# All tiles that TensorE turns, issued as products with the unit matrix

## What was changed

Every `pe.transpose` of a data tile becomes a float32 matrix product of the same operands, with the same output, waits and order. The two transposes of a single element (L1763, L1882), which only carry a semaphore, stay.

```diff
+            def turned(out_ap, src, unit):
+
+                return pe.matmul(out_ap, src, unit, start=True, stop=True)
+
...
-                            e = pe.transpose(ps(nm)[:, 256 * k + P * i:256 * k + P * i + P],
+                            e = turned(ps(nm)[:, 256 * k + P * i:256 * k + P * i + P],
                                              src[:, i, P * (2 * g + k):P * (2 * g + k) + P], ident)
...
                     for c in range(2 * (i + 1)):
-                        e = pe.transpose(ps(nm)[:, P * c:P * c + P], scr[:, u % 2, P * c:P * c + P], ident)
+                        e = turned(ps(nm)[:, P * c:P * c + P], scr[:, u % 2, P * c:P * c + P], ident)
...
                     for b in range(4):
-                        e = pe.transpose(ps(nm)[0:CAP, P * b:P * b + P], yT[:, 4 * g + b], ident)
+                        e = turned(ps(nm)[0:CAP, P * b:P * b + P], yT[:, 4 * g + b], ident)
```

More of the change, by code:

```diff
@@ L1666, in _ @@
                         for c in range(4):
-                            e = pe.transpose(ps(nm)[0:HD, P * c:P * c + P], q_of[i][:, HD * (4 * g + c):HD * (4 * g + c) + HD], ident)
+                            e = turned(ps(nm)[0:HD, P * c:P * c + P], q_of[i][:, HD * (4 * g + c):HD * (4 * g + c) + HD], ident)
                         done(nm, e)
@@ L1673, in _ @@
                     for a in range(2):
-                        e = pe.transpose(ps(nm)[:, 256 * i + P * a:256 * i + P * a + P], ca[:, a, P * i:P * i + P], ident)
+                        e = turned(ps(nm)[:, 256 * i + P * a:256 * i + P * a + P], ca[:, a, P * i:P * i + P], ident)
                 done(nm, e)
@@ L1682, in _ @@
                         for i in range(NT):
-                            e = pe.transpose(ps(nm)[0:HD, 256 * b + P * i:256 * b + P * i + P], kn[:, i, b, HD * k:HD * k + HD], ident)
+                            e = turned(ps(nm)[0:HD, 256 * b + P * i:256 * b + P * i + P], kn[:, i, b, HD * k:HD * k + HD], ident)
                     done(nm, e)
@@ L1714, in _ @@
                 for a in range(KVH):
-                    e = pe.transpose(ps(nm)[0:HD, NCMP * a:NCMP * a + NCMP], kcn[:, a], ident[0:NCMP, 0:NCMP])
+                    e = turned(ps(nm)[0:HD, NCMP * a:NCMP * a + NCMP], kcn[:, a], ident[0:NCMP, 0:NCMP])
                 done(nm, e)
@@ L1724, in conv_back @@
                         for i in range(NT):
-                            e = pe.transpose(ps(nm)[:, 256 * a + P * i:256 * a + P * i + P], lnb[:, i, P * a:P * a + P], ident)
+                            e = turned(ps(nm)[:, 256 * a + P * i:256 * a + P * i + P], lnb[:, i, P * a:P * a + P], ident)
                     done(nm, e)
@@ L1778, in c_turn @@
                         for c in range(4):
-                            e = pe.transpose(ps(nm)[0:NCMP, P * c:P * c + P], pc[:, 4 * g + c], ident)
+                            e = turned(ps(nm)[0:NCMP, P * c:P * c + P], pc[:, 4 * g + c], ident)
                         done(nm, e)
@@ L1840, in _ @@
                         for i in range(NT):
-                            e = pe.transpose(ps(nm)[0:HD, 256 * a + P * i:256 * a + P * i + P], knx[:, i, 2 * g + a], ident)
+                            e = turned(ps(nm)[0:HD, 256 * a + P * i:256 * a + P * i + P], knx[:, i, 2 * g + a], ident)
                     done(nm, e)
@@ L1855, in _ @@
                     for c in range(XH):
-                        e = pe.transpose(ps(nm)[0:HD, P * c:P * c + P], kn[:, i].rearrange("p b t -> p (b t)")[:, HD * c:HD * c + HD], ident)
+                        e = turned(ps(nm)[0:HD, P * c:P * c + P], kn[:, i].rearrange("p b t -> p (b t)")[:, HD * c:HD * c + HD], ident)
                     done(nm, e)
@@ L1909, in _ @@
                     for i in range(NT):
-                        e = pe.transpose(ps(nm)[:, 256 * a + P * i:256 * a + P * i + P],
+                        e = turned(ps(nm)[:, 256 * a + P * i:256 * a + P * i + P],
                                          kn[:, i].rearrange("p b t -> p (b t)")[:, P * a:P * a + P], ident)
@@ L2017, in gate_tiles @@
                     for i in range(NT):
-                        e = pe.transpose(ps("gateT")[0:CAP, P * i:P * i + P], og[:, i], ident)
+                        e = turned(ps("gateT")[0:CAP, P * i:P * i + P], og[:, i], ident)
                     done("gateT", e)
```

## What the kernel has to compute

```python
for layer in range(2):
    z = rms_norm(h, norm_mix[layer]) @ w_in[layer]          # 1024 -> 2072
    y = concatenate([_rms(s5_mixer(...)), _rms(conv_mixer(...)), _rms(nsa_mixer(...))]) * mix_out_norm[layer]
    h = h + y @ w_out[layer]
    h = h + cross_attention(rms_norm(h, ...), rms_norm(mem, ...), ...)   # 4 heads, 256 memory tokens
    hn = rms_norm(h, norm_ffn[layer])
    h = h + (swiglu(hn, ...) if layer == 0 else moe_swiglu(hn, ...))     # layer 1: top 2 of 8 experts
```

## Where the time went without the edit

| | us |
|---|---|
| median of 3 runs (lowest to highest) | 1479.38 (1476.85 to 1482.88) |
| profiled execution, its own time | 1482.07 |
| span in the profile | 1480.2 |
| TensorE matmul busy (share) | 1395.1 (94%) |
| TensorE weight load busy | 1125.0 (76%) |
| VectorE busy | 644.6 (44%) |
| ScalarE busy | 423.7 (29%) |
| mean granted TensorE clock | 0.928 of full |

### One profiled run, no edit

How to read it: one execution, slowest core, us unless ns; L and a number is a source line. 1 busy time by engine, 2 the same in 40 slices (tenths; PEclk the granted TensorE clock), 3 DMA queues, 4 the chain that set the end, 5 groups by cost and what they waited for, 6 DMA issues and landing times.

```text
span 1480.2 us, 48320 instructions
## 1 busy us (share of the span) xinstructions
PE 1395.1 (94%) x21424; PEld 1125.0 (76%) x21424; DVE 644.6 (44%) x1401; ACT 423.7 (29%) x833; POOL 122.0 (8%) x173
## 2 busy tenths in 40 slices
PE   6999997899999989999976999999999999999997
PEld 4755555577777766655454999999999999999996
DVE  6854431201422018335223455555555545555554
ACT  4413421300102013034122333333333333333332
POOL 1570000000000107300000000000000000000000
PEclk9997597799999989876976899999999999999999
DMA  8420006224333063100065799999999999999990
GB/s 351 169 97 19 1 1 244 109 86 163 119 145 142 0 253 126 75 1 1 5 251 213 283 427 425 427 425 427 427 426 426 425 427 425 426 426 427 426 388 30
DMA packets 32577, 357.67 MB, mean 242 GB/s; under 512 B 3683, under 2 KB 5347, under 8 KB 6412
## 3 DMA queue, kind: packets, MB, share of 16 engines
q1 hardware_dynamic: 30368, 353.78, 57.8%
q10 hardware_dynamic: 2156, 3.18, 0.6%
HBM read 355.88 MB, written 1.06 MB: 241 GB/s over the span
## 4 chain that ended last, share of the span: by engine, by line
PE 87%; DVE 6%; POOL 2%; ACT 2%; issue 2%; DMA 0%; DVEq 0%; ACTq 0%; POOLq 0%
PE bank L1992 27%; PE bank L1489 25%; PE bank L2008 13%; PE bank L1941 5%; PE bank L1497 3%; PE bank L2054 2%; PE bank L1742 2%; PE bank L1509 2%; PE bank L1979 2%; PE bank L1802 1%; PE bank L1630 1%; PE bank L1571 1%; PE bank L1865 1%; POOL ring L879 1%; POOL ring L880 1%
## 5 line engine op out<-in xcount | busy, mean ns | idle before, releaser
L1992 PE MATMUL bank<-R,ring 128*64 128x80 f32 x11264 | 423.4, 233 | 0.7 <-DVEq L923 0.7
L1992 PEld LDWEIGHTS bank<-R,ring 128*64 128x64 f32 x11264 | 404.8, 137 | 8.4 <-issue 8.4
L1489 PE MATMUL bank<-ring 128*128 128x256 f32 (+2 forms) x1536 | 391.7, 413 | 8.8 <-issue 3.9
L1489 PEld LDWEIGHTS bank<-ring 128*128 128x128 f32 (+1 forms) x1536 | 286.6, 197 | 111.5 <-issue 74.4
L803 ACT ACTIVATE ring<-ring 128x1024 f32<-128x1024 f32 x176 | 186.0, 1057 | 146.7 <-PE bank L2008 146.7
L2008 PE MATMUL bank<-zz,ring 128*64 128x80 f32 x5632 | 224.7, 233 | 0.0
L2008 PEld LDWEIGHTS bank<-zz,ring 128*64 128x64 f32 x5632 | 207.9, 137 | 0.0
L1451 DVE SCALAR_TENSOR_TENSOR zz<-zz,bank 128x80 f32<-128x80 f32 x176 | 41.7, 237 | 199.8 <-PE bank L1992 199.3
L1430 DVE COPY ring<-ring 128x1024 f32<-128x1024 f32 x177 | 121.3, 685 | 1.9 <-DVE R L1420 1.9
L1434 DVE COPY ring<-ring 128x1024 f32<-128x1024 f32 x177 | 121.4, 686 | 0.2
L799 ACT ACTIVATE X<-bank 128x80 f32<-128x80 f32 x176 | 41.7, 237 | 248.9 <-PE bank L1992 248.9
(11 more groups left out here) (281 smaller groups left out, 1119.1 us busy)
## 6 DMA issues: line engine op xcount, KB each, us to landing
ring<-moe_w_dram SPq DMA_DIRECT2D x177, 1536.0 KB, 11.0
ring<-ffn_w_dram SPq DMA_DIRECT2D x11, 3072.0 KB, 10.0
ring<-w_in_dram SPq DMA_DIRECT2D x6, 2048.0 KB, 9.6
ring<-w_out_dram SPq DMA_DIRECT2D x4, 2048.0 KB, 8.8
ring<-w_x_dram SPq DMA_DIRECT2D x2, 3072.0 KB, 9.9
ring<-w_small_dram SPq DMA_DIRECT2D x2, 2896.0 KB, 9.5
ring<-w_in_dram SPq DMA_DIRECT2D x2, 2144.0 KB, 20.6
ring<-bias_rows_dram ACTq DMA_DIRECT2D x1, 1536.0 KB, 8.1
```

What stands on the lines that cost most here:

```text
L1489: i = pe.matmul(out_ap, a, b, start=(k == 0), stop=(k == n - 1))
L1992: e = pe.matmul(pb[out_bank][c0:c0 + 64, 0:CAP], half[:, P * k + c0:P * k + c0 + 64], xg[:, k], start=(k == 0), stop=(k == KT - 1), tile_p ...
```

## A guess before measuring

The prediction took TensorE, busy 94% of the span, to bound the kernel. Its terms, 8 + 12 - 20 - 4 - 5 = -9 us, gave 1470 us, range 1448 to 1522.

## Measured

Run time went up by 2.1%.

The changed kernel takes 1509.62 us (median of 4 runs, 1508.19 to 1511.28) against 1478.52 us before (median of 4 as well): ratio 1.0206, 95% interval 1.0181 to 1.0231, so it is slower by about 31 us. The forecast was 1470 us with a range of 1448 to 1522 us: the time lies in the range and on the wrong side. The span of the profiled execution went from 1480.2 to 1508.3 us, 28.1 us more, and the mean granted clock rose from 0.928 to 0.948. The granted clock is the share of TensorE's full 2.4 GHz that it is let run at; in these traces it is at any moment 1.00 or, at half clock, 0.50 (1.2 GHz).

A forecast was written before the change was run, and what follows sets the result against it.

The forecast's parts named there:

- The bound and the size of a pass: Whole kernel: TensorE busy 94% of the span; a product's second pass adds about 90 to 135 ns a tile at full clock.
- Queries, keys, convolution, memory and the mixer's output: Tiles turned at full clock outside the experts: the second passes were forecast to cost +12 us.
- The experts: Experts at full clock: 80 turned tiles were forecast to cost +8 us.
- Transposes do not raise the clock and products do: Attention and norms: products as turns would lift TensorE from half clock, 1.2 GHz, where transposes seem not to.
- The rival that the forecast named for the other side: Attention: 64-row scores keep half clock, some 150 tiles a layer cost 250 ns more, near 1520 us; slower by over 0.5%: 0.38.
- Self attention: 37 us at half clock become 13 us other work and 9 us turned tiles; -10 us a layer, -20 in all.
- the softmax: Attention: softmax on ScalarE and VectorE gives back several us of the clock gain, leaving -10 us a layer.
- Cross attention: Cross attention: a gain of -4 us if products lift the clock.
- The norms' turns: The five norms' turns at half clock, with the products behind them: a gain of -5 us.

## Looking back

### Why the prediction was wrong

**The cause of the measured outcome.** The change was forecast to gain 9 us and cost 31. A float32 product is two passes through TensorE where a transpose is one, so each of the 492 turned tiles got one more matmul and weight load (21424 matmuls became 21916), on the engine that bounds the kernel. Issuing every tile twice as a transpose, with the same number of passes but no product, alone made the kernel slower by 1.52% (1.10 to 1.94), of the 2.06% that the change cost. The two intervals overlap a little, and what the rest is stays open: a pass of a product is hardly longer than a transpose (109 to 112 ns against 109 ns at full clock, 213 ns for both at half). The clock could pay for the second passes in self attention; in cross attention, where scores over 64 of 128 rows kept it at half, it could not, and 10.7 of the 28.1 us are there.

**The bound and the size of a pass: right at full clock.** The forecast said that TensorE bounds the kernel, and 90 to 135 ns more for each tile at full clock. The mixer's output, 16 tiles at full clock, took 1.41 us more, 88 ns a tile; the eight tiles that an expert turns back went from 1.07 to 1.97 us, 113 ns a tile. Queries, keys, convolution, memory and the mixer's output were forecast at +12 us and took 9.2 us more.

**The experts: half the forecast.** It said +8 us, it was +3.7. Of the 0.9 us that the turn back of an expert's output grew, only 0.5 us is left from its start to the start of the scatter products (1.32 to 1.81 us), since the wait for ScalarE's copy (0.25 us) went and the copy of the first half ran under the longer turn of the second. The gate's two tiles added 0.24 us an expert. The first expert's first products also met a full clock, 2.44 us instead of 4.19.

**"Transposes do not raise the clock and products do": the step that failed.** On it hung -20 us for self attention and -4 us for cross attention; measured were +1.3 and +10.7 us, over both layers. It was read from two stretches: 16 transposes of a norm that stay at half clock for 4.2 us, and 5 us of attention in which TensorE shows as busy throughout at half clock. Neither shows what was read from it.

- Single transposes do lift the clock. In the kernel with products in the two attentions only, the FFN norms are turned by the same 16 single transposes, with the same gaps, after the same 3.9 us wait as before; the clock fell to half during the first transposes and rose again 3.8 us after the first of them in layer 0 and 4.0 us in layer 1, with only transposes since the wait. The products behind them in layer 0 had full clock throughout and took 13.89 us instead of 15.55. In the kernel before it had already fallen during that wait in layer 0 and rose 8.5 us after the first transpose. So the moment varies with the same instructions, and what sets it is open.
- With every tile issued twice as a transpose, the granted clock rose from 0.50 to 1.00 in a row of transposes, some 3.5 us after the first of them, which had come after 3.9 us of idle; self attention's clock rose from 0.65 to 0.83, with products to 0.79. The Trainium skill, "TensorE: Matmul & The Clock Gate", Part 4, says that full clock does not engage for transposes; these traces show that it does, and the measurement decides.
- In both attentions it was mostly the scores, which contract over 64 of 128 rows. With them over all rows and single transposes kept, self attention fell from 62.5 to 52.1 us and its clock rose from 0.65 to 0.84, cross attention fell from 19.3 to 14.6 us at 0.88 instead of 0.61, and the kernel took 1448.67 us, 2.3% less than before (1.8 to 2.8%). The rival that the forecast named for the other side, 64-row scores that hold the clock at half, was thus the true mechanism in cross attention. Its price was set too high, at 1520 us: self attention did gain clock, and the two attentions turn 92 tiles a layer, not 150. The 150 tiles a layer at 250 ns do not give that price either; they would be 75 us.

**Self attention.** The clock rose from 0.65 to 0.79 with the products, which paid for the second passes, 63.7 us against 62.5, and no more; in layer 1 it took 62.5 us against 62.4. The forecast's gain also left too little for the softmax: in the changed kernel TensorE waits 2.2 us for ScalarE in the middle of the stage, and the clock is at half again behind that wait.

**Cross attention: the largest loss.** The clock stayed low, 0.66 in layer 0 (0.61 before), and the stage grew from 19.3 to 24.3 us in layer 0 and from 19.0 to 24.7 us in layer 1, where -4 us was forecast. With cross attention's scores over all 128 rows in the changed kernel it takes 17.8 us at 0.91, and the kernel 1495.63 us instead of 1509.62.

**The norms' turns: right in kind, small.** -5 us was forecast for the five norms at half clock, and -1.0 us came out for five of the six (the first, which lies in the start, gave another 1.6 us): the products behind the turns got back up to 2.3 us, the turns themselves grew by up to 2.1 us. With products for these tiles alone, the memory's and the mixer output's among them, the kernel took the same time as before (ratio 1.0001, 0.9978 to 1.0024).

**The start** was forecast with nothing but the turns' size and came out 5.3 us longer in the profiled run. There a wait for GpSimd was 2.96 us (1.31 before), and 16 product instructions behind it took 6.19 us instead of 3.72, at a clock of 0.58. That is mostly not the change: other kernels that use transposes up to there needed 2.3 and 5.2 us more than the kernel before, and three more that use products there 1.3, 2.1 and 5.4 us. Of the turns in it, the memory's 16 tiles took 1.0 us more.

### What to carry to other kernels

Turn float32 tiles by transposes on a kernel that TensorE bounds: a product with the unit matrix is a second pass, and a gain in clock has to pay for it first. Where a stretch of busy TensorE stays at half clock, look for the instructions that fill only part of the array before blaming the mode of others, and test it by filling the rows: here that was worth 33 us, about as much as the whole change cost. It was a test only, as the added rows change the scores; rows of zeros in both operands would leave them as they are, and no such kernel was run. Two facts that point the same way in one trace (low clock, many transposes) are a correlation; the cheap test is to double the suspect and see what the clock does.

### What the runs showed of the hardware that was not expected

- Transposes alone lifted the granted clock from 0.50 to 1.00: some 3.5 us after the first of them in the kernel that issued each twice, and 3.8 and 4.0 us after the first of 16 single ones in the kernel with products in the attentions only. With the same 16 transposes of the FFN norm of layer 0 it rose after 8.5 us in the kernel before.
- Scores over 128 rows instead of 64, with the same columns and passes, raised the clock of self attention from 0.65 to 0.84 and of cross attention from 0.61 to 0.88; in self attention of layer 0 the added rows of the moving operand were zeros, in layer 1 they held other data, and both layers gained 10 to 12 us.
- A pass of a float32 product with 128 columns started 109 to 112 ns after the one before at full clock and 213 ns at half, a float32 transpose of as many columns 109 ns and 213 ns. So inside a row of tiles the cost of a product over a transpose is its second pass.
